# Attention and mLSTM of the second layer as one program: seven steps of an mLSTM chunk among each 20 attention steps

## The chip, the cores and the metric

The kernel runs on one core of a Trainium2 chip. The metric is the device time of one execution in microseconds (us). A core has five engines that run side by side, each in the order of its own program: TensorE (PE, with its weight loads shown as PEld), VectorE (DVE), ScalarE (ACT), GpSimd (POOL) and SyncE (SP, which only issues DMAs here). They wait for one another on semaphores. Matrix products go from SBUF to PSUM, which has eight banks of 512 fp32 values on each of 128 partitions.

## The reference, cut to what matters

Two transformer blocks follow each other on 2048 tokens of width 1024. The change lies in the second block, in two parts that both read the block's input projection and are both read by its output projection, but don't read each other:

```python
# attention: 8 heads, q and k of width 96, v of width 64
s = (einsum(q_nope, k_nope) + einsum(q_rope, k_rope)) * scale
s = where(k_chunk <= q_chunk, s, -1e30)          # causal by chunks of 64
attn_out = softmax(s) @ v
# mLSTM: 4 heads of width 128, a state C carried from chunk to chunk
xc = silu(causal_conv(x_m)); mq, mk = xc @ w_mq, xc @ w_mk; mv = x_m @ w_mv
qk = (mq @ mk.T) * w_intra
num = qk @ mv + w_inter * (mq @ C);  h = num / den
C = decay * C + (ws * mk).T @ mv
ml_out = (norm(h) + skip * xc) * silu(z)
x = x + concat(attn_out, ml_out) @ w_o
```

## The kernel before

The kernel is a row of 15 stages, each a program of all engines with its own SBUF, PSUM and semaphores; at its end all engines meet. `build` (L3361) calls them in order. The three that matter follow one another: `stage_attention2` (L1834, tiles named F_), `stage_gates` (L2060, G_, the forget and input gates of all chunks, made from the input projection alone) and `stage_mlstm` (L2158, L_).

Attention works head by head (8 heads). A head has 40 steps j, each a pair of a block c of 512 queries and a tile kt of 128 keys: 4 steps for c = 0, then 8, 12 and 16; the last four of each block are diagonal tiles, cut to 512, 384, 256 and 128 queries and run in two parts. An fp32 product is made from three products of halves: `kh`, `qh`, `vh` are roundings to a shorter format, `kl`, `ql`, `vl` what is left. At step j TensorE issues the three score products of step j + 2 (`scores`, L2018 to L2020) into one of four banks, and then the three value products of step j (L2046 to L2051) into `psO`. In between ScalarE takes the exponential twice, once in fp32 (`e`, L2001) and once rounded (`eh`, L2002), and VectorE subtracts (`el` = `e` - `eh`, L1965; for diagonal tiles L1962 and L1963). At a block's end VectorE copies the sum out (`take`, L1945), TensorE turns it (`turn`, L2025), and VectorE divides (`divide`, L1949, L1953). After step 19 VectorE rounds the next head's operands (`high`, L1939 to L1941), and GpSimd subtracts them (`low`, L1903 to L1905). SyncE loads a head's four operands, two heads ahead in two buffers.

The mLSTM stage walks through 16 chunks of 128 tokens; the state `cst` makes them a chain. For a chunk GpSimd makes the convolution in eight instructions (`front`, L2300 to L2306), ScalarE its sigmoid from exponentials and a logarithm (L2346 to L2348), VectorE the product `xc` (L2410). TensorE turns x and xc (L2492, L2494), projects them (L2499 to L2502), makes the scores (L2507), reads the state (L2513), updates it (L2515) and multiplies scores and values (L2519), each time for four heads and into banks of its own. VectorE makes the masked exponent (`w`, L2404, L2405), weighs the keys (L2415), the scores (`pr`, L2421) and the sums, divides and norms (L2427 to L2456); ScalarE copies from PSUM (L2352 to L2358) and takes squares and roots. GpSimd's four instructions of `tail` (L2311 to L2318) finish the chunk, and SyncE stores it. Inputs and results have two buffers, and the convolution of the next chunk runs beside the current one.

Of the kernel before, what the change touches and what calls it, by code (L numbers as in the profile page):

```python
# [18 lines left out]
F32R = mybir.dt.float32r  # L19
# [1814 lines left out]
def stage_attention2(nc, d):  # L1834

    QC = 512
    CH = S // QC
    PAIRS = [(c, kt) for c in range(CH) for kt in range((c + 1) * QC // P)]  # L1840
    J = len(PAIRS)
    with ExitStack() as stack:
        st = Stage(nc, "F", stack)
        ident = st.sb("ident", [P, P])
        kT = st.sb("kT", [QD + 1, 2, S])
        qa = st.sb("qa", [QD + 1, 2, S])
        v1 = st.sb("v1", [P, 2, NT, VD + 1])
        kh, kl, qh, ql = (st.sb(name, [QD + 1, 2, S], F32R) for name in ("kh", "kl", "qh", "ql"))
        vh, vl = (st.sb(name, [P, 2, NT, VD + 1], F32R) for name in ("vh", "vl"))
        e = st.sb("e", [P, 4, QC])  # L1850
        eh = st.sb("eh", [P, 4, QC], F32R)
        el = st.sb("el", [P, 4, QC], F32R)
        oT = st.sb("oT", [VD + 1, 2, QC])
        rs = st.sb("rs", [P, QC // P])
        ao = st.sb("ao", [P, 2, QC // P, VD])
        psS = [st.ps(f"psS{s}", [P, QC]) for s in range(4)]
        psO = [st.ps(f"psO{g}", [P, QC]) for g in range(2)]
        psR = st.ps("psR", [P, QC // P, VD + 1])
        set_done = st.sem("set_done")
        c_loaded = st.sem("c_loaded")  # L1860
        loaded = [st.sem(f"loaded{k}") for k in range(2)]
        h_free = st.sem("h_free")
        s_done = st.sem("s_done")
        e_done = st.sem("e_done")
        el_done = st.sem("el_done")
        high_done = st.sem("high_done")
        low_done = st.sem("low_done")
        pv_done = st.sem("pv_done")
        oT_ready = st.sem("oT_ready")
        t_done = st.sem("t_done")  # L1870
        r_ready = st.sem("r_ready")
        ao_ready = st.sem("ao_ready")
        stored = [st.sem(f"stored{k}") for k in range(2)]

        def shape(j):

            c, kt = PAIRS[j]
            first = max(0, kt * P - c * QC)
            return c, kt, first, QC - first, kt * P >= c * QC

        with nc.Block() as block:

            @block.sync
            def _(sp):
                sp.dma_start(ident[:], d["ident"]).then_inc(c_loaded, 16)
                sp.wait_ge(set_done, 1)
                with sp.Fori(0, MH // 2) as i:
                    for k in range(2):
                        h = 2 * i + k
                        count, row, col = ahead(sp, h + 1, h * QD, h * VD)  # L1890
                        sp.wait_ge(low_done, count)
                        sp.dma_start(kT[0:QD, k], d["kT2"][bass.ds(row, QD)]).then_inc(loaded[k], 16)
                        sp.dma_start(qa[0:QD, k], d["qT2"][bass.ds(row, QD)]).then_inc(loaded[k], 16)
                        sp.dma_start(qa[QD:QD + 1, k], d["negm2"][bass.ds(h, 1)]).then_inc(loaded[k], 16)
                        sp.dma_start(v1[:, k, :, 0:VD], d["v2"][:, bass.ds(col, VD)].rearrange("(t p) c -> p t c", p=P)).then_inc(loaded[k], 16)

            @block.gpsimd
            def _(pool):
                pool.sem_inc(low_done, 2)

                def low(h, k):
                    pool.wait_ge(high_done, h + 1)
                    nc.gpsimd.tensor_tensor(kl[:, k], kT[:, k], kh[:, k], ALU.subtract)  # L1903
                    nc.gpsimd.tensor_tensor(ql[:, k], qa[:, k], qh[:, k], ALU.subtract)
                    nc.gpsimd.tensor_tensor(vl[:, k], v1[:, k], vh[:, k], ALU.subtract).then_inc(low_done, 1)  # L1905

                def store(h, c):
                    pool.wait_ge(ao_ready, h * CH + c + 1)
                    at = d["attn2"][c * QC:(c + 1) * QC, bass.ds(h * VD, VD)].rearrange("(t p) v -> p t v", p=P)
                    pool.dma_start(at, ao[:, c % 2]).then_inc(stored[c % 2], 16)  # L1910

                def head(h, k, last=False):
                    store(h, 0)
                    store(h, 1)
                    if not last:
                        low(h + 1, 1 - k)
                    store(h, 2)
                    store(h, 3)

                low(0, 0)  # L1920
                with pool.Fori(0, MH // 2 - 1) as i:
                    for k in range(2):
                        head(2 * i + k, k)
                head(MH - 2, 0)
                head(MH - 1, 1, last=True)
                for k in range(2):
                    pool.wait_ge(stored[k], 16 * MH * CH // 2)

# [1470 lines left out]
```

## Time and profile before

| | us |
|---|---|
| median of 3 runs (lowest to highest) | 5403.57 (5400.78 to 5412.85) |
| the profiled execution | 5401.97 |
| its span, first to last instruction | 5400.4 |
| mean granted clock of TensorE | 0.851 |
| busy: PE, DVE, ACT, POOL | 4339.2 (80%), 2544.0 (47%), 1790.8 (33%), 930.2 (17%) |

The page's slices give each engine's busy tenths in 40 equal parts of the span (135 us each); the granted clock is the share of 2.4 GHz that TensorE got, and has two levels, 0.5 (1.2 GHz) and 1.0, so a mean between them is a mix of both. The stages of the change lie in slices 20 to 28. Attention and mLSTM hold no costly group by themselves in the page's fifth part, since the same work repeats on many lines; they are read stage by stage, in stretches of time.

### The profile page before, as it was taken

Reading aid. Unit: us, or ns where it says so; the run is one execution under the profiler, and the core shown is the slowest. Engines: PE = TensorE matmul, PEld = TensorE weight load, DVE = VectorE, ACT = ScalarE, POOL = GpSimd, SP = SyncE. Lnnn points to the kernel's source line nnn. Section 1 sums busy time; section 2 is a strip of 40 time slices with the busy share of each in tenths; the row PEclk is TensorE's granted clock in tenths of the full one; section 3 lists DMA queues with packets and bytes.
Section 4 is the critical chain, followed back from the end, with each engine's and each line's share of the span. In section 5 each row is a group of like instructions: output and inputs, shape, how many; then the busy total and the mean of one; then the engine's idle time right before and its main releaser. Section 6 shows DMA issues by size and latency. Waiting matters only on the chain. (4 is left out here: it accounts for less than half of the span.)

```text
span 5400.4 us, 59465 instructions
## 1 busy us (share of the span) xinstructions
PE 4339.2 (80%) x19007; PEld 3127.6 (58%) x19029; DVE 2544.0 (47%) x3999; ACT 1790.8 (33%) x3689; POOL 930.2 (17%) x984
## 2 busy tenths in 40 slices
PE   6997896999989599765569999344497399999588
PEld 5885453666657488530046666244386377777466
DVE  4555996666653311239945454355433322222255
ACT  2221003888872222331034445122221011122255
POOL 0002100000001000000022121166400333333110
PEclk9998997999999799875567777677697599999799
DMA  3113302111014311242031110222243199999532
GB/s 114 64 64 92 93 11 51 26 25 23 23 66 157 132 56 66 80 115 67 12 68 24 36 22 6 59 69 81 90 165 110 53 379 367 365 367 365 204 125 94
DMA packets 246456, 592.17 MB, mean 110 GB/s; under 512 B 65363, under 2 KB 127001, under 8 KB 217421
## 3 DMA queue, kind: packets, MB, share of 16 engines
q1 hardware_dynamic: 194809, 313.01, 18.3%
q0 software_dynamic: 51552, 278.03, 14.6%
q8 instruction: 43, 0.70, 0.1%
q14 instruction: 52, 0.43, 0.0%
HBM read 464.01 MB, written 132.19 MB: 110 GB/s over the span
## 5 line engine op out<-in xcount | busy, mean ns | idle before, releaser
L1012 DVE TENSOR_TENSOR C_el<-C_e,C_eh 128x512 fp32r<-128x512 f32 (+1 forms) x544 | 373.3, 691 | 252.1 <-ACT C_eh L1044 249.9
L1043 ACT ACTIVATE C_e<-C_psS 128x512 f32<-128x512 f32 (+1 forms) x544 | 326.8, 601 | 148.8 <-PE C_psS L1064 117.5
L1044 ACT ACTIVATE C_eh<-C_psS 128x512 fp32r<-128x512 f32 (+1 forms) x544 | 323.4, 595 | 0.0
L656 DVE TENSOR_REDUCE B_mx<-B_ps 128x1 f32<-128x1024 f32 x256 | 296.8, 1217 | 22.4 <-PE B_ps L746 21.4
L2979 DVE COPY X_xT<-X_psT 128x512 f32<-128x512 f32 x64 | 44.3, 692 | 487.9 <-PE X_psT L2877 487.9
L337 PE MATMUL A_psG<-A_wh,A_uh 128*128 128x512 f32 (+1 forms) x656 | 252.0, 384 | 23.0 <-DVE A_late L447 7.8
L846 PE MATMUL M_ps<-M_kb,M_qb 96*128 96x512 bf16 (+2 forms) x320 | 147.3, 555 | 149.2 <-DVE M_mx L872 78.8
L1063 PE MATMUL C_psS<-C_qs,C_kh 128*128 128x512 f32 (+1 forms) x544 | 220.0, 404 | 47.8 <-DVE C_qs L991 40.9
L338 PE MATMUL A_psG<-A_wl,A_uh 128*128 128x512 f32 (+1 forms) x656 | 248.5, 379 | 0.0
L339 PE MATMUL A_psG<-A_wh,A_ul 128*128 128x512 f32 (+1 forms) x656 | 248.2, 378 | 0.0
L2888 PE MATMUL X_psG<-X_wg,X_xT 128*128 128x256 f32 x1024 | 233.7, 382 | 5.1 <-DMA X_wu<-in_w_up_e,X_ix 4.9
L1965 DVE TENSOR_TENSOR F_el<-F_e,F_eh 128x512 fp32r<-128x512 f32 x192 | 133.1, 696 | 218.3 <-ACT F_eh L2002 218.3
L1090 PE MATMUL C_psO<-C_el,C_vh 128*65 128x512 f32 (+1 forms) x544 | 218.3, 401 | 17.6 <-DVE C_el L1012 17.0
L1247 PE MATMUL O_psH<-O_wh,O_mh 128*128 128x512 f32 x512 | 207.4, 405 | 30.1 <-DVE O_ml L1283 30.1
L2888 PE MATMUL X_psG<-X_wu,X_xT 128*128 128x256 f32 x1024 | 231.5, 379 | 0.0
L2906 PE MATMUL X_psY<-X_wd,X_aT 128*128 128x512 f32 x512 | 230.4, 593 | 1.0 <-DVE X_aT L2988 1.0
L1087 PE MATMUL C_psO<-C_eh,C_vh 128*65 128x512 f32 (+1 forms) x544 | 220.8, 406 | 3.5 <-ACT C_eh L1044 3.5
L1064 PE MATMUL C_psS<-C_qh,C_kl 65*128 65x512 f32 (+1 forms) x544 | 216.9, 399 | 0.0
L1088 PE MATMUL C_psO<-C_eh,C_vl 128*65 128x512 f32 (+1 forms) x544 | 215.6, 396 | 0.0
L1541 PE MATMUL D_psG<-D_wh,D_uh 128*128 128x512 f32 (+2 forms) x512 | 188.4, 368 | 26.9 <-DVE D_ul L1571 26.9
L2888 PEld LDWEIGHTS X_psG<-X_wu,X_xT 128*128 128x128 f32 x1024 | 194.6, 190 | 26.5
L2888 PEld LDWEIGHTS X_psG<-X_wg,X_xT 128*128 128x128 f32 x1024 | 191.4, 192 | 29.3 <-DMA X_wu<-in_w_up_e,X_ix 5.3
(507 smaller groups left out, 10140.4 us busy)
## 6 DMA issues: line engine op xcount, KB each, us to landing
y<-X_y SPq DMA_DIRECT2D x64, 512.0 KB, 4.3
L_xs<-xm SPq DMA_DIRECT2D x64, 256.0 KB
A_late<-in_w_in SPq DMA_DIRECT2D x8, 1152.0 KB, 5.1
A_x<-in_x SPq DMA_DIRECT2D x16, 512.0 KB, 4.6
gates<-A_late SPq DMA_DIRECT2D x16, 512.0 KB, 2.7
C_qq<-hT POOLq DMA_DIRECT2D x32, 256.0 KB
O_mixed<-attn SPq DMA_DIRECT2D x32, 256.0 KB, 3.8
O_gt<-gates SPq DMA_DIRECT2D x16, 512.0 KB, 4.6
```

Source lines behind the costliest of these rows:

```text
L337: nc.tensor.matmul(out, uh[:, k, kd], wh[:, kd, at], start=(kd == 0), stop=False)
L338: nc.tensor.matmul(out, uh[:, k, kd], wl[:, kd, at], start=False, stop=False)
L339: return nc.tensor.matmul(out, ul[:, k, kd], wh[:, kd, at], start=False, stop=(kd == KD - 1))
L656: nc.vector.reduce_max(mx[:, u // 2, u % 2:u % 2 + 1], ps[u % 2][:], AX_X).then_inc(m_done, 1)
L1012: nc.vector.tensor_tensor(el[0:rows, slot], e[0:rows, slot], eh[0:rows, slot], ALU.subtract).then_inc(el_done, 1)
L1043: nc.scalar.activation(e[0:rows, slot], psS[slot][0:rows], ACT.Exp)
L1044: nc.scalar.activation(eh[0:rows, slot], psS[slot][0:rows], ACT.Exp).then_inc(e_done, 1)
L1063: nc.tensor.matmul(psS[slot][0:rows], kh[:, g, keys], both, start=True, stop=False)
L1087: nc.tensor.matmul(psO[g][0:HD + 1], vh[0:rows, kt, g], eh[0:rows, slot], start=(kt == 0), stop=False)
L1090: nc.tensor.matmul(psO[g][0:HD + 1], vh[0:rows, kt, g], el[0:rows, slot], start=False, stop=(kt == KT - 1)).then_inc(pv_done, 1)
L2888: mm = nc.tensor.matmul(psG[k][:, q], xT[:, k, kd], w[:, b, kd * DE:(kd + 1) * DE], start=(kd == 0), stop=(kd == KD - 1))
L2906: mm = nc.tensor.matmul(psY[:, half * 512:(half + 1) * 512], aT[:, j], wd[:, b, j * D + half * 512:j * D + (half + 1) * 512], start=(j == ...
```

## The change

`stage_attention2` and `stage_mlstm` are taken out, and one stage, `stage_attention2_mlstm`, does the work of both behind `stage_gates`:

```diff
-    stage_attention2(nc, d)
     stage_gates(nc, d)
-    stage_mlstm(nc, d)
+    stage_attention2_mlstm(nc, d)
```

Each head carries two chunks, a = 2h and b = 2h + 1. The eight banks are four for scores, two for outputs, and two, `psX` and `psY`, that all mLSTM steps and the turned output share; so the steps of a chunk are cut to at most two banks each, and each waits until the one before has been read. The arithmetic is the same as before. The products of the convolution overwrite their input. Of the heads' fp32 operands, the chunk's x rows, gates, z, w, normed values and result there is now one buffer, not two. TensorE's program of a head, the old parts shortened; the remarks behind a call name the semaphore that it waits for:

```diff
+                    for j in range(J):
+                        if j + 2 < J:
+                            scores(j + 2)
+                        if j == 0:
+                            if not first:
+                                pe.wait_ge(ao_ready, h * CH)
+                            turn_x(a, 0)                  # waits for xc_ready
+                        if j == 3:
+                            project_qk(a)                 # xT_ready
+                        if j == 6:
+                            project_kv(a)                 # m_ready
+                        if j == 8:
+                            pe.wait_ge(kw_ready, a + 1)
+                            pe.wait_ge(v_ready, a + 1)
+                            turn(0)
+                        if j == 10:
+                            scores_of(a)                  # kw_ready
+                        if j == 12:
+                            pe.wait_ge(ao_ready, h * CH + 1)
+                            read_state(a)                 # pr_ready, c_ready
+                        if j == 14:
+                            update_state(a)               # i_ready, v_ready
+                        if j == 16:
+                            pe.wait_ge(c_ready, a + 1)
+                            turn(1)
+                        if j == 18:
+                            pe.wait_ge(ao_ready, h * CH + 2)
+                            within(a)                     # c_ready
+                        if j == 20:
+                            pe.wait_ge(n_ready, a + 1)
+                            turn_x(b, 1)
...
+                        if j == 36:
+                            within(b)
+                        pe.wait_ge(e_done, h * J + j + 1)
...
+                    pe.wait_ge(n_ready, b + 1)
+                    turn(CH - 1)
```

Chunk b has its steps at 20, 23, 26, 30, 32, 34 and 36, with `turn(2)` at 28. VectorE and ScalarE do a step's part behind the `el` or the exponentials of a later attention step (the numbers are the steps):

```diff
+                        # VectorE, behind el(j)
+                        if j == 2 and not first:
+                            squares(a - 1)
+                        if j == 4 and not first:
+                            normed(a - 1)
+                        if j == 7:
+                            weighted_keys(a)
+                        if j == 9:
+                            divide(h, 0)
+                        if j in (8, 10, 14) and not last:
+                            high(h + 1, 1 - k, (8, 10, 14).index(j))
+                        if j == 11:
+                            within(a)
+                        if j == 12:
+                            exponents(b)
+                        if j == 13:
+                            from_state(a)
+                        if j == 15:
+                            to_state(a)
+                        if j == 17:
+                            divide(h, 1)
+                        if j == 18:
+                            convolved(b, 1)
+                        if j == 19:
+                            total(a)
+                        if j == 20:
+                            centred(a, first)
+                        if j == 23:
+                            squares(a)
+                        if j == 25:
+                            normed(a)
...
+                        # ScalarE, behind the exponentials of j
+                        if j == 2:
+                            turned(a)
+                        if j == 5:
+                            projected(a)
+                        if j == 8:
+                            values(a)
+                        if j in (14, 15, 16):
+                            sigmoid(b, j - 14)
+                        if j == 17:
+                            decays(b)
+                        if j == 21:
+                            squared(a)
+                        if j == 24:
+                            rooted(a)
...
+                        if j in (35, 36, 37) and not last:
+                            sigmoid(b + 1, j - 35)
```

GpSimd's and SyncE's order of a head, and how a chunk is loaded:

```diff
+                def head(h, k, last=False):               # GpSimd
+                    front(2 * h + 1)
+                    store(h, 0)
+                    if not last:
+                        low(h + 1, 1 - k)
+                    store(h, 1)
+                    tail(2 * h, 0)
+                    if not last:
+                        front(2 * h + 2)
+                    store(h, 2)
+                    store(h, 3)
+                    tail(2 * h + 1, 1)
...
+                def load_chunk(n):                        # SyncE
+                    count, at = ahead(sp, n, n * P)
+                    if not (isinstance(n, int) and n == 0):
+                        sp.wait_ge(x_turned, count)
+                        sp.wait_ge(dm_ready, count)
...
+                def head(h, first=False, last=False):
+                    if not last:
+                        load_head(h + 1)
+                    load_chunk(2 * h + 1)
+                    if not first:
+                        out_and_z(2 * h - 1)
+                    if not last:
+                        load_chunk(2 * h + 2)
+                    out_and_z(2 * h)
```

Ahead of the first head GpSimd makes the low halves of head 0 and then the convolution of chunk 0; behind the last, the last chunk is normed and stored.

## Rows read from the trace of the kernel before

**Rows 1.** Busy time by stretch: start us, length, busy us of PE, PEld, DVE, ACT, POOL (instructions), clock, DMA.
```profile
2714.90:2748.00 33.10, 0.05 (x1) 0.05 (x1) 8.23 (x5) 1.28 (x1) 11.27 (x3) 0.50 0.62 129
2748.00:3399.50 651.50, 617.33 (x2432) 418.18 (x2432) 314.17 (x565) 317.95 (x897) 121.99 (x53) 0.78 0.12 26
3454.50:3494.30 39.80, 0.00 (x0) 0.00 (x0) 4.93 (x7) 3.81 (x5) 13.89 (x11) 0.50 0.51 153
3494.30:3883.70 389.40, 189.81 (x1152) 175.48 (x1152) 200.00 (x349) 89.09 (x172) 243.68 (x182) 0.71 0.24 68
```

**Rows 2.** The same view of one attention head (h = 6), in stretches of equal clock.
```profile
3237.00:3257.00 20.00, 20.00 (x59) 13.28 (x58) 5.92 (x15) 7.59 (x24) 0.76 (x1) 0.50 0.03 7
3257.00:3266.70 9.70, 9.70 (x51) 6.56 (x49) 3.59 (x12) 5.24 (x20) 0.75 (x1) 1.00 0.06 14
3266.70:3270.20 3.50, 3.50 (x11) 2.42 (x12) 1.98 (x3) 1.48 (x3) 0.00 (x0) 0.58 0.00 0
3270.20:3284.80 14.60, 13.85 (x66) 9.59 (x64) 9.77 (x17) 8.89 (x26) 4.18 (x2) 0.97 0.04 9
3284.80:3297.70 12.90, 10.47 (x30) 6.56 (x29) 9.76 (x7) 4.34 (x8) 10.52 (x3) 0.50 0.00 0
3297.70:3319.20 21.50, 20.72 (x100) 14.57 (x99) 9.55 (x20) 12.15 (x32) 0.76 (x1) 0.98 0.03 6
```

**Rows 3.** TensorE's timeline in attention: start us, duration, line; idle time before it in brackets.
```profile
3236.55 0.69 PE L2025 MATMUL F_psR<-F_ident,F_oT 65*128 65x65 f32 x4 [0.78 <-DVE F_oT L1945]
...
3253.93 0.63 PE L2018 MATMUL F_psS<-F_qh,F_kh 97*128 97x512 f32 x1
...
3256.49 0.63 PE L2018 MATMUL F_psS<-F_qh,F_kh 97*128 97x512 f32 x1
...
3381.60 0.39 PE L2018 MATMUL F_psS<-F_qh,F_kh 97*128 97x512 f32 x1
...
3382.99 0.40 PE L2018 MATMUL F_psS<-F_qh,F_kh 97*128 97x512 f32 x1
```

**Rows 4.** TensorE's timeline within one mLSTM chunk; xN joins N instructions.
```profile
3662.55 0.64 PE L2500 MATMUL L_psD<-L_xcT,L_wts 128*128 128x128 f32 x2
3662.98 0.63 PE L2501 MATMUL L_psI<-L_wts,L_xcT 128*128 128x128 f32 x2
...
3667.40 0.39 PE L2501 MATMUL L_psI<-L_wts,L_xcT 128*128 128x128 f32 x2
3667.63 0.39 PE L2502 MATMUL L_psI<-L_wts,L_xmT 128*128 128x128 f32 x2
3668.89 1.13 PE L2507 MATMUL L_psA<-L_mq,L_mk 128*128 128x128 f32 x8 [0.88 <-DVE L_mk L2414]
3669.86 1.06 PE L2513 MATMUL L_psI<-L_cst,L_mq 128*128 128x129 f32 x8
```

**Rows 5.** Tile F_el: ns min/median/max; then GpSimd's lines in attention: busy us, mean ns.
```profile
L1962 DVE TENSOR_TENSOR F_el<-F_e,F_eh x128: 206/217/3885, 2750.8 to 3388.6; 64x64 fp32r<-64x64 f32 x128
...
L1903 POOL TENSOR_TENSOR F_kl<-F_kT,F_kh 97x2048 fp32r<-97x2048 f32 x7 | 41.4, 5919 | 28.7 <-DVE F_vh L1941 28.7
L1904 POOL TENSOR_TENSOR F_ql<-F_qa,F_qh 97x2048 fp32r<-97x2048 f32 x7 | 31.6, 4513 | 0.0
L1905 POOL TENSOR_TENSOR F_vl<-F_v,F_vh 128x1040 fp32r<-128x1040 f32 x7 | 25.2, 3603 | 0.0
```

**Rows 6.** Tiles L_w and L_xs: duration ns min/median/max, first and last start us, forms.
```profile
L2405 DVE SCALAR_TENSOR_TENSOR L_w<-L_w,L_mask x16: 691/1641/1645, 3480.6 to 3842.0; 128x512 f32<-128x512 f32 x16
L2421 DVE TENSOR_TENSOR L_pr<-L_psA,L_w x16: 676/678/691, 3506.4 to 3865.2; 128x512 f32<-128x512 f32 x16
...
L2300 POOL TENSOR_TENSOR L_ct<-L_xs,L_cw x64: 1252/1270/1727, 3480.0 to 3844.7; 128x512 f32<-128x512 f32 x64
```

**Rows 7.** Tile L_hh, the norm's last product: duration ns, first and last start us.
```profile
L2456 DVE TENSOR_TENSOR L_hh<-L_hh,L_hst x16: 691/693/695, 3517.4 to 3875.8; 128x512 f32<-128x512 f32 x16
```

**Rows 8.** Busy time in a stretch of the first layer's attention, columns as in rows 1.
```profile
1150.00:1250.00 100.00, 94.92 (x394) 59.83 (x394) 61.43 (x95) 80.16 (x150) 6.35 (x10) 0.97 0.09 21
```

More of the change, by code:

```diff
@@ L2270, in store, with out_and_z @@
+                def out_and_z(n):
                     count, = ahead(sp, n + 1)
                     sp.wait_ge(o_ready, count)
[L2272 to L2281 removed]
@@ L2287, in _ @@
+                head(MH - 1, last=True)
+                out_and_z(NT - 1)
+                sp.wait_ge(o_stored, 16 * NT)
             @block.gpsimd
@@ new lines, in _ @@
+                front(0, first=True)
+                chain.at(3)
+                head(0, 0)
+                chain.at(15)
+                head(1, 1)
+                with pool.Fori(1, MH // 2 - 1) as i:
+                    chain.at(24 * i + 3)
+                    head(2 * i, 0)
+                    head(2 * i + 1, 1)
+                    assert chain.n == 24
+                chain.at(12 * (MH - 2) + 3)
+                head(MH - 2, 0)
+                head(MH - 1, 1, last=True)
+                for k in range(2):
+                    pool.wait_ge(stored[k], 16 * MH * CH // 2)
@@ new lines, in _ @@
+                for part in range(3):
+                    sigmoid(0, part)
+                decays(0)
+                chain.at(2)
+                head(0, first=True)
+                head(1)
+                with act.Fori(1, MH // 2 - 1) as i:
+                    chain.at(2 * 6 * i + 1)
+                    for k in range(2):
+                        head(2 * i + k)
+                    assert chain.n == 12, chain.n
+                chain.at(6 * (MH - 2) + 1)
+                head(MH - 2)
+                head(MH - 1, last=True)
@@ new lines, in scores_of, with read_state @@
+                def scores_of(n):
+                    pe.wait_ge(kw_ready, n + 1)
+                    for h in range(MLH):
+                        mm = nc.tensor.matmul(side[0][:, h], mk[:, h], mq[:, h], start=True, stop=True)
+                    mm.then_inc(qk_done, 1)
+                def read_state(n):
+                    pe.wait_ge(pr_ready, n + 1)
+                    if not (isinstance(n, int) and n == 0):
+                        pe.wait_ge(c_ready, n)
+                    for h in range(MLH):
+                        mm = nc.tensor.matmul(pair[h // 2][:, h % 2], mq[:, h], cst[:, h], start=True, stop=True)
+                    mm.then_inc(i_done, 1)
@@ new lines, in update_state, with within @@
+                def update_state(n):
+                    pe.wait_ge(i_ready, n + 1)
+                    pe.wait_ge(v_ready, n + 1)
+                    for h in range(MLH):
+                        mm = nc.tensor.matmul(pair[h // 2][:, h % 2], kw[:, h], v1[:, h], start=True, stop=True)
+                    mm.then_inc(u_done, 1)
+                def within(n):
+                    pe.wait_ge(c_ready, n + 1)
+                    for h in range(MLH):
+                        mm = nc.tensor.matmul(pair[h // 2][:, h % 2], pr[:, h], v1[:, h], start=True, stop=True)
+                    mm.then_inc(n_done, 1)
@@ L2524, in stage_route @@
+                        head(2 * i + k, k)
 def stage_route(nc, d):
```

836 lines of the change are left out of this document (393 added, 443 removed).

## The prediction

> **What bounds the kernel now.** I read the page's slices first, then the busy time by stage, then one attention head in stretches of equal clock, then the order of instructions on TensorE, and last the tiles on which VectorE and GpSimd meet. The change touches two of the fifteen stages: the second layer's attention (tiles F_) and its mLSTM (tiles L_). From the first instruction of F to its last store it is 33.1 + 651.5 = 684.6 us, for L 39.8 + 389.4 = 429.2 us, together 1113.8 us of the profiled 5402.0 us [rows 1] (1.6 us under the median 5403.6). The gates stage between them only changes its place.
>
> F is bound by TensorE: 617 us busy of 651.5, against 314 us on VectorE, 318 on ScalarE, 122 on GpSimd [rows 1]. L is bound by nothing but its own chain: in its 389.4 us TensorE works 190, VectorE 200, ScalarE 89 and GpSimd 244, and one chunk follows the other at about 24.3 us. The reader is to see that 16 chunks of serial latency stand behind eight heads of TensorE work, and that the other three engines have room beside the heads.
>
> One head lasts 82.2 us, and its two clock levels matter more than anything else [rows 2]: 20.0 us at the lower level (granted 0.50, 1.2 GHz) from the head's start, then 9.7 us at 2.4 GHz, a dip of 3.5, 14.6 full, 12.9 low, 21.5 full. The fall at 3284.8 comes when the low halves of the next head are made on GpSimd (TensorE idles 2.4 us of the 12.9), the one at the head's start behind the diagonal tiles and the turn of the last output, for which TensorE idles 0.78 us [rows 3]. A whole pair of 128 keys and 512 queries (six matmuls) takes 3382.99 - 3381.60 = 1.39 us at 2.4 GHz and 3256.49 - 3253.93 = 2.56 us at 1.2 GHz [rows 3].
>
> **The change part by part.** Removed: L as a stage, all 429.2 us, its loading of 39.8 us included, and F's 684.6 us. Added: one stage of a start, eight heads with two chunks each, and an end.
>
> *TensorE work of a chunk.* A chunk has 8 transposes and 64 instructions of the same width (each fp32 product is two). At 1.2 GHz two instructions of the projections start 0.43 us apart, 0.213 each; at 2.4 GHz two are 0.22 apart, 0.111 each, and the scores' eight take 0.97 us [rows 4]. With the transposes at the same spacing the steps cost, full / half clock: turn of x 0.9 / 1.7; each of the two projections (16 instructions) 1.8 / 3.4; scores, state read, state update and within-chunk product 0.95 / 1.7 each. A chunk is 8.3 us at full and 15.3 at half clock.
>
> *One head.* I keep the clock pattern of rows 2 and lay each step into the stretch where the diff puts it. Into the first low stretch (attention steps 0 to 6) fall the turn of x and the query and key projection of the first chunk: 1.7 + 3.4 = 5.1. Into the second long low stretch fall its within-chunk product, the second chunk's turn and its two projections: 1.7 + 1.7 + 3.4 + 3.4 = 10.2. At full clock run one projection and seven small steps: 1.8 + 7 x 0.95 = 8.4. The low halves now start after step 14 and not after step 19, so about three more whole pairs run in the low stretch: 3 x (2.56 - 1.39) = 3.5 (bounds 0 and 7, no pair or six). Collisions of VectorE and GpSimd, below: 3. Sum: 82.2 + 5.1 + 10.2 + 8.4 + 3.5 + 3 = 112.4 us.
>
> *Collisions.* VectorE's subtraction el has two inputs in SBUF. Beside GpSimd's long subtractions of 5.9, 4.5 and 3.6 us, a 64x64 el of 0.22 us took up to 3.89 us [rows 5]: it stood until GpSimd's instruction ended. In L the masked exponent, also with two SBUF inputs, has a median of 1.64 us against 0.69 at least, while pr, with one input in PSUM, stays at 0.68 beside the same GpSimd work of 1.27 us an instruction [rows 6]. So a collision costs 0.95 us with the short instructions. The change lays 24 of them (12 a chunk, 15.2 us of GpSimd) into each head. The price is between nothing (VectorE's queue is ahead of TensorE each time) and 24 x 1.27 = 30.5 us (each is waited out). VectorE's own work per head is 40.6 us from rows 2 plus 2 x 200/16 = 25.0, 65.6 us: 1.6 us per attention step, 2.6 with one collision, against 2.8 us that a step has on TensorE in a head of 112.4. So only bursts cost: I take 3 us, nearest to the lower end. The long subtractions stay three per head, and their idle 2.4 us is already in the 82.2. The Trainium skill, "SBUF — State Buffer", section on the two sides of SBUF, says that the port pair of VectorE and GpSimd is an exclusive lock, held for a whole instruction, and only against VectorE operations with two SBUF inputs or in a two-port mode. Rows 5 and 6 agree with that rule, and it speaks against this change: by it alone every collision is waited out, which is the dear end of the bounds.
>
> *Waits in order of the program.* TensorE's steps stand two or more attention steps behind what feeds them, 2.8 us at full clock (two pairs), and the copies in between are one or two of 0.6 to 0.7 us, so I cost them at nothing; without that cover each would be about one copy, 0.7 us, for 14 steps 10 us a head. The longest chain is on GpSimd: a chunk's norm is released at step 4 or 25, then come three products of the last chunk and eight of the next convolution, 11 x 1.27 = 14 us, before ScalarE may take its sigmoid at step 14 or 35. Ten whole pairs at full clock are 13.9 us, and the mLSTM steps among them (a projection and three small steps, 4.7 us) and a turn bring them to 19: covered, with 5 us to spare; if it is late, ScalarE's exponentials of the next pairs wait behind the sigmoid, and TensorE behind them. SP's loads (five a chunk, four a head, now single buffered) are issued at step 0 or 20 and read some ten steps later; the attention stores on GpSimd now wait behind a convolution or the low halves, but their buffer is next needed twelve steps on. ScalarE gets 2 x 89.1/16 = 11 us more on 39.7 a head, GpSimd 30.5 on 17.0: neither comes near 112.4. The copies, sums and norms of the chunk are hidden there.
>
> *Start and end.* F's 33.1 us to its first matmul stay. The first turn of x waits, behind GpSimd's low halves, for the first convolution and sigmoid; in L these took from 3480.0 [rows 6] to 3494.3, 14.3 us. Start: 47.4 us; the constants' loading stands beside it. The last chunk's norm to the last store is 3883.7 - 3875.8 = 7.9 us [rows 7], with about 3 before it for squares and root: 11 us. The last head has no low halves to make; it ended after 75.5 us in F, so 6.7 less.
>
> *Sum.* 47.4 + 8 x 112.4 - 6.7 + 11 = 950.9 us in place of 1113.8: 163 us less, 5402.0 - 162.9 = **5239 us**. (The same sum without chunks gives 33.1 + 8 x 82.2 - 6.7 = 684 us, which is F as measured.)
>
> **The rivals.**
>
> *The clock stays at 2.4 GHz.* For it: in the first layer's attention, of the same form, the granted clock is 0.97 over 100 us [rows 8], and a chunk's projections bring L to full clock inside the chunk [rows 4]. Against it: F's own low stretches are 36 of 82 us. The low stretches hold 36.4 - 2.4 = 34 us of attention work; at a ratio of 1.7 (2.56/1.39 = 1.84 for whole pairs; my estimate, lower for the small diagonal tiles) these are 20 at full clock. A head is then 82.2 - 14 + 17 + 3 = 88 us, the sum 756, the time 5044. The Trainium skill, "TensorE: Matmul & The Clock Gate", section "What's actually happening", says that the throttled clock is the default and activity releases it; by that rule a denser stream is favoured.
>
> *Half of GpSimd's instructions are waited out.* For it: the 3.89 us of rows 5, and VectorE's queue, which now holds waits for TensorE and so falls behind. Against it: the slack of 0.2 us a step above, and that operations with a PSUM input don't collide. 15 us in place of 3: a head of 124.4, 1047 us, time 5335.
>
> *The clock stays at 1.2 GHz, and the kernel is slower.* Each step waits for another engine; if TensorE idles at those waits as at a head's end, where a turn's 0.8 us stood before 20 low us, and there are now fourteen such places, the level never holds. The head is then 1.7 x (82.2 - 14 - 4 of idling) = 109 of attention, 2 x 15.3 of chunks and 7 of idling and collisions: 147 us, the sum 1228, the time 5516. The stage is slower than the two before from (1113.8 + 6.7 - 58.4)/8 = 133 us a head. Against it: whole pairs bring the clock back each time in rows 2, and L's sparse stream holds 0.71 [rows 1].
>
> **How the numbers follow.** Forecast 0.65, full clock 0.12, half of the collisions 0.15, half clock 0.08. The first three are faster; 0.2% is 11 us, about what a measurement of this kernel can tell, and lies between 131 and 134 us a head, 0.02, taken from the third: faster 0.90, same 0.02, slower 0.08. The range runs from 5130 (98.7 us a head: more than half of what the low stretches cost is gone) to 5350 (126 us: the third case with its bounds on the low halves); the first and last rivals, 0.20, lie outside.
>
> **What would show it.** A stage of about 950 us, head after head at 105 to 120 us; the granted clock of the stage between 0.65 and 0.8, with low stretches at each head's start and around the low halves; el at 0.69 us away from GpSimd and up to 1.6 beside it; TensorE idle under 12 us a head, none of it put down to GpSimd's cx. The forecast is wrong if ScalarE or TensorE waits several us at each chunk for the convolution, if the clock is above 0.9 or near 0.5, or if a head is longer than 126 us.

## The result, and the profile after

The changed kernel takes 5116.3 us (median of 4 runs, 5110.8 to 5126.6) against 5406.3 for the one before, run beside it: a ratio of 0.946, 95% interval 0.945 to 0.948. That is 290 us less, where 163 were forecast; the time lies 14 us below the range of 5130 to 5350.

The busy time by stage of the kernel after (columns as in [rows 1]: start to the first scores, on to the first turn of x, the heads, the end):

```profile
2775.80:2807.70 31.90, 0.59 (x2) 0.53 (x3) 7.92 (x10) 1.28 (x1) 12.51 (x4) 0.50 0.82 211
2807.70:2820.60 12.90, 2.62 (x9) 2.13 (x7) 3.17 (x3) 2.65 (x7) 9.85 (x8) 0.50 0.72 152
2820.60:3596.20 775.60, 709.18 (x3575) 532.45 (x3575) 585.91 (x896) 403.27 (x1080) 403.96 (x232) 0.88 0.22 58
3596.20:3607.00 10.80, 0.00 (x0) 0.00 (x0) 1.67 (x3) 0.52 (x3) 5.81 (x5) 0.50 0.12 36
```

The merged stage lasts 831 us; F and L were 1113.8 [rows 1]. The eight heads hold 775.6 of it, some 97 each, and TensorE is still the engine that fills them. The number to stop at is the clock: 0.88, where F alone had 0.78, though 16 chunks with all their waits have been added.

One head in stretches of equal clock (answers to [rows 2]):

```profile
3113.24:3117.20 3.96, 3.96 (x16) 3.67 (x17) 1.23 (x3) 1.84 (x8) 1.92 (x2) 0.50 0.14 33
3117.20:3137.90 20.70, 20.70 (x119) 15.65 (x118) 13.86 (x26) 12.74 (x41) 13.07 (x9) 0.99 0.28 89
3137.90:3140.90 3.00, 3.00 (x12) 2.45 (x10) 3.00 (x3) 1.09 (x2) 3.00 (x2) 0.50 0.00 0
3140.90:3154.90 14.00, 11.92 (x65) 8.71 (x65) 13.84 (x17) 8.48 (x16) 9.32 (x6) 0.99 0.05 11
3154.90:3164.90 10.00, 7.52 (x21) 5.00 (x22) 9.97 (x5) 2.27 (x6) 9.12 (x4) 0.50 0.06 13
3164.90:3207.60 42.70, 40.36 (x221) 30.05 (x220) 34.42 (x64) 24.19 (x64) 18.62 (x12) 0.98 0.38 97
```

Before, the low stretch from a head's start lasted 20.0 us. Here it is 4.0 (some 7 with the end of the head ahead), and the low time is 17 of 94 us, not 36 of 82. This is the shortest of the heads in the middle: over all, the low stretch at a head's start lasts 4 to 17 us in the seven heads behind the first, and six heads have 22 us of low time on average (table below). TensorE's timeline shows where the clock comes back (start, duration, line; xN joins N instructions):

```profile
3113.24 0.70 PE L2544 MATMUL F_psY<-F_ident,F_oT 65*128 65x65 f32 x4 [0.78 <-DVE F_oT L2206]
...
3116.51 0.41 PE L2539 MATMUL F_psS<-F_qh,F_kl 97*128 97x256 f32 x1
3116.72 0.90 PE L2482 MATMUL F_psX<-F_ident,F_xs 128*128 128x128 f32 x4
3117.46 0.60 PE L2484 MATMUL F_psY<-F_ident,F_xc 128*128 128x128 f32 x4
3117.99 0.24 PE L2607 MATMUL F_psO<-F_eh,F_vh 64*65 64x64 f32 x1
```

The idle 0.78 us of the output's turn is as it was [rows 3]. Then come the eight transposes of the turn of x: the first four take 0.90 us, the second four 0.60. The clock rises within them. The waits of TensorE from 2820 to 3590 (total us, times, longest):

```profile
PE F_psO L2612 <- DVE F_el L2293: 51.4, 29, 3.3
PE F_psX L2482 <- DVE F_xc L2230: 10.3, 1, 10.3
PE F_psS L2537 <- issue: 6.4, 2, 3.3
PE F_psY L2544 <- DVE F_oT L2206: 5.6, 7, 0.9
```

One wait is large, that for el, 51 us in eight heads; and two gaps of three us stand under "issue", where no engine was waited for. The copies, norms and the convolution of the chunks do not appear beyond the first turn of x, which belongs to the start. The tile el itself (duration ns min/median/max):

```profile
L2293 DVE TENSOR_TENSOR F_el<-F_e,F_eh x192: 677/949/5042, 2830.1 to 3584.7; 128x512 fp32r<-128x512 f32 x192
```

Before, the same operation had a median of 693 and a maximum of 828 ns in its 192 instances; the collisions with GpSimd are there.

### The profile page after: what moved, and what is told of

Read it like the earlier page. It is cut to its first block and busy times, and to the rows that moved or that the text cites. A ratio compares the mean times of both kernels' runs of the same rounds, so it can differ in the third digit from the quotient of the medians.

```text
span 5125.1 us, 58779 instructions
## 1 busy us (share of the span) xinstructions
PE 4248.8 (83%) x19007; PEld 3072.8 (60%) x19029; DVE 2614.6 (51%) x3983; ACT 1788.0 (35%) x3704; POOL 971.4 (19%) x984
## 5 line engine op out<-in xcount | busy, mean ns | idle before, releaser
L2293 DVE TENSOR_TENSOR F_el<-F_e,F_eh 128x512 fp32r<-128x512 f32 x192 | 262.3, 1375 | 75.9 <-ACT F_eh L2426 74.3
```

The lines of the kernel that those rows point to most:

```text
L2293: nc.vector.tensor_tensor(el[:, slot], e[:, slot], eh[:, slot], ALU.subtract).then_inc(el_done, 1)
```

## The experiments

For all kernels one measure is used: the six heads that follow each other from the end of the first to the end of the seventh, by the busy time in that window. Low us are the time at 1.2 GHz, good to about 0.4 us a head. The heads come from one profiled execution, the time is the median of all; that execution lies up to 12 us from it (after: 5126.6 against 5116.3, e7: 5085.6 against 5073.9).

```
kernel                        us a head  TensorE busy  idle  low us  clock   time us
before                             81.8          77.9   3.9    37.4   0.77    5403.5
e1 8 transposes at step 0          79.7          75.1   4.6    29.3   0.81    5394.3
e5 all the chunk's products        89.4          86.1   3.4    17.5   0.90    5474.3
after                              97.8          88.2   9.6    21.9   0.89    5116.3
e2 low halves in ten parts         98.3          88.5   9.8    24.1   0.88    5126.3
e3 thin TensorE products           97.5          86.8  10.8    43.4   0.78    5111.5
e4 thin GpSimd                     96.3          89.9   6.4    27.2   0.86    5097.5
e8 TensorE's loop written out      98.2          89.5   8.7    24.6   0.87    5126.6
e6 low halves on VectorE           92.1          86.1   6.0    16.1   0.91    5080.3
e7 four transposes moved           93.4          89.0   4.4    23.0   0.88    5073.9
e9 better start                    93.3          88.9   4.5    23.0   0.88    5067.3
e10 better start, loop out         91.4          87.6   3.8    18.3   0.90    5059.1
e11 more transposes at the end     93.2          89.4   3.8    20.6   0.89    5076.6
e12 spread queue of VectorE        92.0          88.7   3.3    20.8   0.89    5074.3
```

**Eight dense transposes alone, in the kernel before.**

```diff
+ if j == 0:
+     for t in range(8):
+         nc.tensor.transpose(psD[:, t % 4], ident[:], ident[:])
```

> The kernel before, with 8 full-array transposes of the identity (into a bank that nothing reads) put at attention step 0 of each head of the second layer's attention, where the changed kernel has its turn of x. Theory 1 (the clock comes back in a head because a dense stretch of full 128x128 work stands among the small diagonal tiles): the first low stretch of a head falls from 20 us to 6 to 8 us. 13 us at 1.2 GHz become about 7.5 at 2.4 GHz, 1.0 to 1.7 us are added: 4 us a head less, the kernel about 5375 us (5355 to 5390) against 5405. Theory 2 (in the changed kernel the clock is up for another reason: the order of the waits or the idle at a head's start): the stretch stays at 18 to 22 us, and 8 x 1.7 = 14 us are added: 5419.

Measured: 5394.3 us against 5403.5, ratio 0.9985, interval 0.9973 to 0.9997. 64 transposes more make it slightly shorter, not 14 us longer; but the gain, 9 us, is a third of what theory 1 said, and the time lies above its range. The windows of two heads show why:

```profile
2910.10:2916.10 6.00, 5.90 (x23) 5.02 (x23) 2.46 (x8) 2.71 (x12) 0.76 (x1) 0.50 0.11 25
...
2987.50:3008.00 20.50, 20.50 (x65) 14.24 (x66) 5.49 (x14) 6.84 (x23) 0.76 (x1) 0.51 0.03 6
```

The first low stretch ends after 6 us in four of the seven heads read and stays near 20 in three. Both heads issue the same instructions with the same idle in front. On the timeline of TensorE, the first of them:

```profile
2913.86 1.91 PE L2038 MATMUL F_psD<-F_ident 128*128 128x128 f32 x8
2915.69 0.31 PE L2050 MATMUL F_psO<-F_eh,F_vh 64*65 64x64 f32 x1
2915.94 0.47 PE L2052 MATMUL F_psO<-F_eh,F_vh 128*65 128x448 f32 x1
2916.34 0.24 PE L2050 MATMUL F_psO<-F_eh,F_vl 64*65 64x64 f32 x1
2916.51 0.42 PE L2052 MATMUL F_psO<-F_eh,F_vl 128*65 128x448 f32 x1
...
2990.78 1.91 PE L2038 MATMUL F_psD<-F_ident 128*128 128x128 f32 x8
2992.61 0.31 PE L2050 MATMUL F_psO<-F_eh,F_vh 64*65 64x64 f32 x1
2992.86 0.64 PE L2052 MATMUL F_psO<-F_eh,F_vh 128*65 128x448 f32 x1
2993.43 0.31 PE L2050 MATMUL F_psO<-F_eh,F_vl 64*65 64x64 f32 x1
2993.67 0.64 PE L2052 MATMUL F_psO<-F_eh,F_vl 128*65 128x448 f32 x1
```

The same 128x448 product takes 0.47 and then 0.42 us behind the transposes in one head and 0.64 in the other. So work put there can bring the clock back, and does not in every head.

**All TensorE products of the chunks in the kernel before**, as dummies that nothing waits for: the failed step by itself.

```diff
+ if j in (0, 20):         # 8 transposes of the identity into a spare bank
+ if j in (3, 6, 23, 26):  # 8 fp32 products of 128x128
+ if j in (10, 12, 14, 18, 30, 32, 34, 36):   # 4 of them
```

> The kernel before, with all of the changed kernel's TensorE instructions of the mLSTM (16 chunks, 48 transposes and fp32 products of 128x128 each) put as dummies on the identity into the attention heads, at the steps where the changed kernel has its own; nothing waits for them, and VectorE, ScalarE and GpSimd do what they did. The mLSTM stage still runs behind it. It is the failed step alone. Forecast's step (the clock pattern of a head stays, 20.0, 3.5 and 12.9 us at 1.2 GHz, and the products fall into it): 5.1 + 10.2 + 8.4 = 23.7 us a head more, 5403 + 190 = 5593 us. Theory 1 (the dense products shorten the low stretches): the products cost 2 x 8.3 = 16.6 us a head at full clock, and 7 to 11 of them come back: 5455 to 5485 us, the low part of a head under 25 of some 90 us.

Measured: 5474.3 against 5404.4, ratio 1.0122 (1.0103 to 1.0141): 69.9 us more, 8.7 a head (7.7 in the six heads of the table), inside theory 1's numbers and 119 us under the forecast's step. Six heads of before and then of this kernel (columns as in [rows 1]):

```profile
2827.90:3318.50 490.60, 467.22 (x1825) 316.08 (x1825) 243.54 (x426) 238.16 (x672) 101.87 (x42) 0.77 0.11 24
```

```profile
2838.80:3375.40 536.60, 516.37 (x2688) 393.48 (x2688) 242.88 (x426) 238.25 (x672) 102.11 (x42) 0.90 0.10 23
```

863 matmul records more, VectorE, ScalarE and GpSimd untouched, and the clock goes from 0.77 to 0.90, as in the changed kernel (0.89). The products cost 8.7 us a head where 16.6 at full clock were worked out: the attention gives half back. Where it does so differs from head to head. One head of this kernel, its start and the stretch behind it:

```profile
2924.80:2945.30 20.50, 17.25 (x60) 13.05 (x61) 4.20 (x12) 5.42 (x20) 0.76 (x1) 0.50 0.04 9
2945.30:3003.10 57.80, 57.80 (x316) 44.50 (x316) 31.45 (x48) 28.65 (x72) 16.29 (x6) 0.97 0.20 44
```

Of the middle stretch of 12.9 us and the dip ahead of it 3.4 us are left, here and in the six other heads behind the first. The stretch at the start is not always shorter: it lasts 4 to 20 us, 16 or more in four of the seven, though the turn of x and the projection stand in all of them; in the head shown, and in two more, TensorE also stands 3 us at its loop's jump back (last section). TensorE's idle before the products with el falls as well, from 22.1 us in the eight heads to 7.8.

**The opposite: most of the chunk's products left out of the changed kernel.** Three quarters of the transposes, projections and scores and half of the state's read and update and of the product within are missing, two thirds in all; everything else stays.

```diff
- for h in range(MLH):
+ for h in range(1):     # (0, 2) for the state and the product within
```

> The changed kernel with the chunk's TensorE products made for one of its four heads alone (state and within-chunk product for two of four, so that both banks are written): three quarters of the transposes and projections and half of the others are left out, all waits, copies and GpSimd work stay. Theory 1 (the dense chunk steps bring the clock back): the first low stretch of a head is 15 us or more again, the granted clock of the stage 0.80 or less, and the time falls by little: the products left out are some 5 us a head at full clock each chunk, 10 a head, and 6 to 9 come back: 5080 to 5130. Theory 2 (the clock is up for another reason): the clock stays at 0.88, a head is 10 to 11 us shorter, the time 5030.

Measured: 5111.5 us (one run), as theory 1 had it. Six heads of after and of this kernel:

```profile
2919.80:3506.30 586.50, 529.14 (x2688) 395.70 (x2688) 459.34 (x678) 304.52 (x816) 329.47 (x186) 0.89 0.24 62
```

```profile
2908.00:3493.20 585.20, 520.67 (x2112) 362.46 (x2112) 447.83 (x678) 301.15 (x816) 329.69 (x186) 0.78 0.23 62
3101.40:3121.80 20.40, 20.40 (x63) 14.25 (x64) 8.13 (x16) 9.85 (x31) 9.15 (x8) 0.50 0.32 96
```

576 records fewer and the same time, 585.2 for 586.5 us: the clock is back at 0.78, and the first low stretch back at 20.4 us (second row of the second fence, one head; it is 19 to 22 us in all seven behind the first).

**What the collisions cost.** GpSimd's twelve instructions a chunk work on 64 of 512 columns; the rest of convolution, skip and gate is left out.

```diff
- nc.gpsimd.tensor_tensor(cx[:], ct[:], cb[:], ALU.add)
+ nc.gpsimd.tensor_tensor(cx[:, 0:64], ct[:, 0:64], cb[:, 0:64], ALU.add)
```

> The changed kernel with the twelve GpSimd instructions of a chunk (convolution, skip, gate) 64 of 512 columns wide; the other columns are left out. Waits and counts stay. It prices what GpSimd's short instructions take from VectorE in a head. Forecast's term: 3 us a head, 24 us in all, the kernel 5092 us (5080 to 5105). Rival (half or more of the 24 instructions are waited out: el's mean is 1.37 us against 0.69): 8 to 15 us a head, 5000 to 5050. If VectorE's queue covers all of it: 5116.

Measured: 5097.5, ratio 0.9425 (0.941 to 0.9441) to before, against 0.9464: 19 us less. Not all of that is collisions. The shorter convolution and tail also stand on the path at the stage's two ends: TensorE's wait at the first turn of x falls from 10.3 to 2.7 us, and from the end of the last head to the stage's last instruction it takes 4.1 us, not 7.8:

```profile
PE F_psX L2484 <- DVE F_xc L2232: 2.7, 1, 2.7
```

The heads between are 1.5 us shorter (96.3 for 97.8), half of the forecast's 3: TensorE's idle falls by 3.2 a head, and 5.3 more at 1.2 GHz take half of it back. The tile el is back at its old duration, away from the long subtractions:

```profile
L2295 DVE TENSOR_TENSOR F_el<-F_e,F_eh x192: 679/693/5021, 2825.9 to 3562.6; 128x512 fp32r<-128x512 f32 x192
```

VectorE's busy time in the six heads falls from 459 to 370 us, 15 a head, and a head gets 1.5 shorter: VectorE is ahead nearly always. The long ones, up to 5.02 us, are still in this kernel.

**The long subtractions of the low halves.** First in shorter instructions on GpSimd:

```diff
- nc.gpsimd.tensor_tensor(kl[:, k], kT[:], kh[:, k], ALU.subtract)
+ for q in range(4):    # a quarter of the columns each; values in halves
+     nc.gpsimd.tensor_tensor(kl[:, k, at], kT[:, at], kh[:, k, at], ALU.subtract)
```

> The changed kernel, with GpSimd's three long subtractions of the low halves made in ten instructions (keys and queries in 4 quarters, values in 2 halves). In the changed kernel two el of 9.4 us in all and one of 4.4 stood beside the long ones, TensorE was idle some 5 us a head there and then ran some 10 us at 1.2 GHz. Theory 1 (VectorE's el stands until GpSimd's instruction ends, so shorter instructions cost less idle, and the clock then holds): el at most 1.6 to 2 us, idle under 2 us, 6 to 9 us a head less in seven heads, the kernel 5055 to 5075 us. Rival (the sum of GpSimd's time decides, one lock is followed by the next at once): within 10 us of 5116.

Measured: 5126.3, ratio 0.9484 (0.9468 to 0.95): no gain, as the rival said, at the edge of its 10 us. In after, two el stand as long as two subtractions (timeline):

```profile
3149.26 4.96 POOL L2121 TENSOR_TENSOR F_kl<-F_kT,F_kh 97x2048 fp32r<-97x2048 f32 x1 [4.53 <-DVE F_vh L2202]
...
3150.36 9.38 DVE L2293 TENSOR_TENSOR F_el<-F_e,F_eh 128x512 fp32r<-128x512 f32 x2
...
3154.18 5.00 POOL L2122 TENSOR_TENSOR F_ql<-F_qa,F_qh 97x2048 fp32r<-97x2048 f32 x1
...
3154.83 0.67 PE L2612 MATMUL F_psO<-F_el,F_vh 128*65 128x512 f32 x1 [2.08 <-DVE F_el L2293]
```

In quarters each el of 128x512 costs 1.1 to 1.8 us in this stretch, but other operations of VectorE with two inputs in SBUF are as slow, the queue slips, and TensorE waits later, up to 3.7 us at a time and in all as long as before, 54 us for el in eight heads against 53:

```profile
3155.51 5.90 POOL L2126 TENSOR_TENSOR F_ql<-F_qa,F_qh 97x512 fp32r<-97x512 f32 x4
3156.03 1.78 DVE L2300 TENSOR_TENSOR F_el<-F_e,F_eh 128x512 fp32r<-128x512 f32 x1
...
3163.86 1.73 DVE L2279 TENSOR_TENSOR F_hh<-F_hh,F_hst 128x512 f32<-128x512 f32 x1
...
3165.51 1.62 DVE L2297 TENSOR_TENSOR F_el<-F_e,F_eh 64x64 fp32r<-64x64 f32 x1
...
3167.58 0.31 PE L2614 MATMUL F_psO<-F_el,F_vh 64*65 64x64 f32 x1 [3.71 <-DVE F_el L2298]
```

Then taken from GpSimd altogether:

```diff
- nc.gpsimd.tensor_tensor(kl[:, k], kT[:], kh[:, k], ALU.subtract)
+ if j in (16, 21, 22, 24, 26, 28, 30, 32, 34, 36):
+     nc.vector.tensor_tensor(kl[:, k, at], kT[:, at], kh[:, k, at], ALU.subtract)
```

> The changed kernel with the low halves (keys, queries, values minus their rounded halves) made on VectorE in ten pieces of 0.7 us, one behind each of ten attention steps from 16 to 36, and none on GpSimd. Splitting them on GpSimd gave nothing, as the same 13 us of GpSimd went against el in smaller parts. Theory (TensorE's wait for el beside the long subtractions, and the low stretch of some 10 us behind it, are the price of GpSimd's 13 us): el waits fall from 51 us to under 20, the low stretch in the middle of a head goes, 7 to 9 us a head in seven heads, and the start loses the 10.3 us in which TensorE waited for the first convolution behind the low halves: 5035 to 5060. Rival (the clock falls there for another reason, or VectorE's queue is late without any lock): only the start's 10 us, 5100 to 5110.

Measured: 5080.3, ratio 0.9402 (0.9386 to 0.9418): 36 us less than the changed kernel, half of what the theory said. The idle falls from 9.6 to 6.0 us a head and the long stretch at 1.2 GHz in the middle is gone from five of the six heads. The waits of TensorE:

```profile
PE F_psO L2621 <- DVE F_el L2297: 24.7, 9, 3.5
PE F_psX L2491 <- DVE F_xc L2234: 10.3, 1, 10.3
PE F_psS L2546 <- issue: 8.4, 2, 4.6
```

The wait for el is halved. What is left stands mostly at step 32, where a low piece and two operations of the next chunk now fall together: 3.4 to 3.5 us in a head, where the changed kernel waited 1.2 to 2.4. The start's 10.3 us did not go: the convolution now waits for the constants.

**The head's first low stretch, and the loop.** Four transposes of the next chunk were put in front of the last turn of a head:

```diff
  pe.wait_ge(n_ready, b + 1)
+ turn_xm(b + 1)          # the four transposes of xs, taken from step 0
  turn(CH - 1)
```

> The kernel with the low halves on VectorE, and further with the four transposes of the unconvolved x of the next chunk put ahead of a head's last turn of the output, where TensorE sat idle 0.78 us, in place of step 0. Theory 1 (dense work brings the clock back, so earlier dense work shortens the low stretch at a head's start): the idle goes, the first low stretch, 4 to 17 us in the changed kernel, falls below 6, 2 to 4 us a head, 15 to 30 us less than with the low halves on VectorE alone. Rival (the place of four transposes decides nothing): within 8 us of it.

5073.9 us, 0.9385 (0.9369 to 0.94): within 8 us, the rival. The 0.78 us of idle went, the low stretch did not: it lasts 4 to 22 us, and a head's low time in the profiled execution is 23.0 us, where e6 had 16.1. TensorE's loop written out, in the changed kernel:

```diff
- with pe.Fori(1, MH // 2) as i:
-     for k in range(2):
-         head(2 * i + k, k)
+ for h in range(1, MH):
+     head(h, h % 2)
```

> The changed kernel with TensorE's loop over head pairs written out (eight heads in a row), all else the same. In the changed kernel TensorE stood 3.1 and 3.3 us before the first scores of heads 4 and 6, where its loop jumps back, and waited for no engine; before had no such gap. These heads are the long ones: 102.2 and 101.3 us against 94 to 98. Theory (the jump's gap and the longer low stretch behind it make the difference): both heads fall to 95 to 97, 10 to 13 us less, 5103 to 5108. Rival (the gap belongs to fetching code, which a written-out row needs as well, or the low stretch is chance): within 5 us of 5116.

5126.6 us, 0.9496 (0.9479 to 0.9513): the gaps under "issue" go, and nothing is gained, the interval lying just above that of the changed kernel; the six heads last 98.2 us on average, and the long ones are simply others. The theory of the two long heads fell.

**A better kernel.** The start first:

```diff
- pool.wait_ge(m_loaded, 16 * 12)
+ pool.wait_ge(w_loaded, 16 * 5)     # the convolution's constants alone
  front(0, first=True)
+ pool.wait_ge(m_loaded, 16 * 7)
```

> The kernel with the low halves on VectorE and the early transposes (5074), and with a start in which the convolution waits for its own five constants alone, not for all twelve, and the first scores don't wait for the projection's scaled weights. In the kernel before it GpSimd's first convolution and TensorE's first scores began at the end of the constants' loads, at 2802.8 and 2803.5 in its trace, 14 us behind the rounded keys. Theory: 8 to 11 us less, 5063 to 5066. Rival (the loads follow each other on the queue and the convolution's come late too): under 3 us.

5067.3 us, 0.938 (0.9365 to 0.9396), 6.5 less, between the theory and the rival, with overlapping intervals; the first scores start 20.2 us after the first load is issued, not 27.3. With the loop written out as well:

> The kernel of the better start, with TensorE's loop over head pairs written out. If the gap at the jump decides: 5 to 12 us less than with the loop, 5052 to 5060. If not: the same.

5059.1 us (5057.8 to 5065.8), 0.9367 (0.9352 to 0.9383). This is the fastest kernel of the study, 57 us below the changed one and 344 below before. The 8 us less than with the loop are what was expected if the gap decides, but the intervals overlap, and in e8 the same edit gained nothing: the price of the gap stays open. Two heads of it, each in its first low stretch and the rest:

```profile
3081.30:3085.90 4.60, 4.60 (x19) 3.98 (x18) 1.87 (x4) 2.48 (x10) 2.05 (x2) 0.50 0.65 109
3085.90:3169.80 83.90, 79.78 (x431) 59.76 (x431) 72.63 (x120) 48.25 (x128) 42.94 (x26) 0.97 0.24 68
3169.80:3191.70 21.90, 21.85 (x74) 16.31 (x74) 7.10 (x16) 9.43 (x29) 10.01 (x9) 0.50 0.60 116
3191.70:3266.20 74.50, 70.93 (x376) 54.05 (x374) 64.71 (x108) 41.23 (x107) 33.52 (x20) 0.94 0.20 53
```

The same program runs one head in 88.5 us and the next in 96.4, mostly by whether the clock comes back after 4.6 or after 21.9 us. An attempt to have it early in every head failed:

```diff
+ if j == J - 1:  turn_xm(b + 1)     # three times in all: here,
  turn_xm(b + 1); turn(CH - 1)       # before the last turn, and at step 0
```

> The kernel of the better start with the loop written out, with the four transposes of the next chunk's unconvolved x made three times: before the last diagonal tile of a head, before the last turn, and at step 0. Theory 1 (dense work brings the clock back): the low stretch at a head's start, 4 to 20 us in turn, is under 8 us in every head; up to 5 us a head come back and 1.0 is added, 10 to 30 us less than without: 5025 to 5045. Rival (a few transposes more don't decide when the clock comes back; it hangs on where they fall): between 8 us more and 8 us less.

5076.6 us, 0.9396 (0.938 to 0.9411): 17 more, which neither the theory nor the rival had. In one of the six heads there is no low stretch at the start at all, in three it lasts 17 us. The last run spread VectorE's work at step 32:

```diff
- LOW = (16, 21, 22, 24, 26, 28, 30, 32, 34, 36)
+ LOW = (16, 17, 21, 22, 24, 26, 28, 29, 30, 36)
- if j == 32: exponents(b + 1)
+ if j in (32, 34): exponents(b + 1, (j - 32) // 2)
```

> The kernel of the better start with the written-out loop (5059), with VectorE's burst at step 32 spread: there a low piece of 1.78 us, the two operations of the next chunk's exponents (0.68 and 1.64) and an el of 1.75 us stood in a row beside GpSimd's convolution, TensorE waited 3.44 us for that el and then ran 3 us at 1.2 GHz. The low pieces go to steps 16, 17, 21, 22, 24, 26, 28, 29, 30 and 36, the second operation of the exponents to step 34. Theory (only bursts of VectorE cost, a spread queue is ahead of TensorE): the waits for el fall from 25 us to under 6, the 3 us low go with them, 3.5 to 5 us a head in seven heads: 5025 to 5035. Rival (GpSimd's lock makes another burst, at the next place): 5050 to 5060.

5074.3 us, 0.9395 (0.9382 to 0.9407): 15 more. The longest wait for el is halved, from 3.4 to 1.8 us:

```profile
PE F_psO L2634 <- DVE F_el L2301: 21.1, 18, 1.8
```

But TensorE's busy time rose with the low stretches, 88.7 us a head for 87.6, and the last head took 89.4 us where it took 83.4. Half a microsecond of idle less bought nothing, as the low stretches took it back. Of the 17 and 15 us, some 6 stand ahead of all that was changed: in the profiled executions the stage's first load (ident) is issued at 2765.0 us in e10 and at 2771.6 and 2771.2 in e11 and e12.

## Why the prediction was wrong

*The step that failed* is "I keep the clock pattern of rows 2 and lay each step into the stretch where the diff puts it". It gave the chunk's products 5.1 + 10.2 + 8.4 = 23.7 us a head. Put alone into the kernel before they cost 8.7. The difference, 15.0 us a head, is 120 us over eight heads; the miss is 5239 - 5116 = 123. The pattern did not stay: with the products in it the low time of a head fell from 37.4 to 17.5 us, so the added products run at full clock for the greater part, and so does more of attention's own work. The thin kernel shows it from the other side: with a third of the products left the low time is back, 43 us a head.

With 8.7 in place of 23.7 the prediction's own sum gives 97.4 us a head and 831 us for the stage, which is what was measured. That it closes so well is partly luck, as two smaller terms were wrong in opposite directions (below).

The rival "the clock stays at 2.4 GHz" had this direction but was too far, at 88 us a head; the middle heads took 97.8, with 22 us low. The truth lies between the two, and the prediction gave it no case of its own. For the rival stood a row that should have weighed more: L's projections, which bring their own chunk to full clock [rows 4], are the instructions that were to be moved. The Trainium skill, "TensorE: Matmul & The Clock Gate", section "What's actually happening", with its sentence that the throttled state is the default and activity releases it, agrees with the direction of e5 (0.77 to 0.90), though not every head's low stretch ended; it was named beside a rival and should have been asked of each step: what does this instruction do to the clock?

*Collisions*: 3 us a head forecast, 1.5 measured (e4). The size was twice too high, the reason held: VectorE loses 15 us a head, and TensorE sees little of it. By the rule of the Trainium skill, "SBUF — State Buffer", section on the two sides of SBUF, an operation of VectorE with two inputs in SBUF is blocked for a whole instruction of GpSimd; the 9.38 us of two el beside subtractions of 4.96 and 5.00 agree with that, while the dear end of the bounds, which followed from it, did not come about, since VectorE's queue was ahead.

*The low halves*: the 2.4 us of idle were taken over from [rows 2]; two waits for el beside them, 2.08 and 2.16 in the head shown, make 4.2, and up to 5.6 in the other heads of the table, so this was too low by 2 to 3 us a head. The term of 3.5 us for their earlier place was not tried by itself; the stretch at 1.2 GHz around them is 10.0 us, not 12.9. Moving them to VectorE gained 36 us, so on GpSimd they cost TensorE time, by idle and clock together; the shares of the two were not told apart.

*Waits in order of the program*, costed at nothing: the waits of TensorE name only el, the turn of the output, the start, and 6.4 us under "issue". None is put down to cx, as said. The two gaps were not foreseen; they are 0.8 us a head on average, and taking them out gained nothing in e8.

*Start and end*: 47.4 and 11 us forecast, 31.9 + 12.9 = 44.8 and 10.8 measured.

*What would show it*: idle under 12 us a head (9.6 on average, 12.5 in the two heads with a gap) and no wait for cx held; a clock between 0.65 and 0.8 and heads of 105 to 120 us did not.

## What to carry to other kernels

Where a stage runs in two clock levels, its low stretches need not be a fixed background to which added TensorE work is laid: price the work at full clock, then ask what it does to the level of its neighbours, and let the range reach to the case in which the work is half paid by that. The quickest test is to put dummy products of the same shape at the same places in the kernel before. And an idle microsecond taken away is worth a look at the clock before it is booked as gain.

## What the runs showed of the hardware

The level changes between identical heads of one program: the first low stretch lasted 6 or 20 us in e1, 4.6 or 21.9 in the two heads of e10, with the same instructions and the same idle ahead. What decides between the two is open, and so is which property of the added products matters, since every run changed their size, number and place together. From e10 to e12 it is other heads that are long, and four executions of one program (e7) lie between 5071.3 and 5085.6, so differences of 10 to 20 us among the last kernels are no ranking of their ideas.

TensorE stood 3.1 and 3.3 us at the two jumps back of its loop over head pairs, in which a head has 448 matmul records and as many weight loads; before, with 304 of each, no such gap is listed. The kernel before with the dummy products has the larger body without anything else changed, and three such gaps:

```profile
PE F_psS L2019 <- issue: 9.3, 3, 3.2
```

The Trainium skill, "Runtime: NRT & Kernel Launch", section "Instruction fetch mechanics", says that a taken branch to code outside the fetched window stalls until it is loaded; these rows agree with that, as does the loop written out, where the gaps are gone.
